# Hybrid decoder layer on eight cores: the compression of the value blocks ahead of the score rows

**Profile.** How to read it: one execution, slowest core, us unless ns; L and a number is a source line. 1 busy time by engine, 2 the same in 40 slices (tenths; PEclk the granted TensorE clock), 3 DMA queues, 4 the chain that set the end, 5 groups by cost and what they waited for, 6 DMA issues and landing times.

```text
span 394.6 us, 4912 instructions; the slowest of 8 cores (392.0 to 394.6 us)
## 1 busy us (share of the span) xinstructions
PE 348.5 (88%) x1801; PEld 287.6 (73%) x1801; DVE 279.6 (71%) x460; ACT 222.8 (56%) x309; POOL 79.6 (20%) x86
## 2 busy tenths in 40 slices
PE   0998999799948999978879999999799789888994
PEld 0787887667948998866748777878588557666773
DVE  1698530999799624479789759448795777787794
ACT  2474401220433237696788648568786786866881
POOL 1010041930056201566653101000020000000000
PEclk9999999999986999999989999999899999999998
DMA  7999834679021033000289998956979999999951
GB/s 187 318 327 300 295 138 152 172 109 191 17 108 53 2 108 107 2 0 4 105 256 323 333 277 244 332 206 166 261 194 264 318 316 323 327 334 316 336 200 53
DMA packets 24552, 79.67 MB, mean 202 GB/s; under 512 B 4007, under 2 KB 5431, under 8 KB 24528
## 3 DMA queue, kind: packets, MB, share of 16 engines
q1 hardware_dynamic: 23488, 76.21, 62.5%
q0 software_dynamic: 1040, 3.15, 3.6%
HBM read 78.88 MB, written 0.76 MB: 202 GB/s over the span
## 4 chain that ended last, share of the span: by engine, by line
PE 45%; issue 28%; DMA 10%; DVE 7%; POOL 4%; ACT 4%; SPq 0%; DVEq 0%; POOLq 0%; ACTq 0%
PE ps L349 9%; PE ps L350 9%; PE ps L351 9%; DMA raw<-in_wk 4%; PE ps L551 3%; DMA gain_post<-in_mix_post_g 3%; DMA raw<-in_memT 2%; PE ps L645 2%; PE ps L625 2%; PE ps L572 2%; PE ps L711 2%; DVE cm_k L1420 1%; PE ps L723 1%; POOL p_win L499 1%; PE ps L724 1%
## 5 line engine op out<-in xcount | busy, mean ns | idle before, releaser
L1280 DVE TENSOR_TENSOR w_l<-raw,w_h 128x1024 fp32r<-128x1024 f32 x60 | 71.9, 1229 | 16.8 <-ACT w_h L992 16.4
L992 ACT ACTIVATE w_h<-raw 128x1024 fp32r<-128x1024 f32 x62 | 63.5, 1054 | 10.4 <-DMA raw<-in_w 7.5
L1278 DVE SCALAR_TENSOR_TENSOR w_l<-raw,sm,w_h 128x1024 fp32r<-128x1024 f32 x40 | 49.7, 1282 | 11.9 <-ACT w_h L990 11.8
L990 ACT ACTIVATE w_h<-raw,sm 128x1024 fp32r<-128x1024 f32 x40 | 45.2, 1150 | 15.7 <-DMA raw<-in_w 12.8
L551 PE MATMUL ps<-mT,raw 128*128 128x256 f32 x128 | 30.6, 398 | 10.6 <-DMA raw<-in_wk 10.5
L551 PEld LDWEIGHTS ps<-mT,raw 128*128 128x128 f32 x128 | 25.1, 199 | 15.2 <-DMA raw<-in_wk 10.9
L520 POOL TENSOR_TENSOR rsb<-ssb,half_neg 128x1 f32<-128x1 f32 x3 | 1.7, 563 | 155.0 <-DVE ssb L1580 155.0
L349 PE MATMUL ps<-w_h,aT_h 128*128 128x512 f32 x76 | 30.9, 406 | 2.0 <-DVE w_l L1278 1.7
L349 PE MATMUL ps<-w_h,hidT_h 128*128 128x512 f32 x64 | 25.7, 402 | 6.1 <-DVE hidT_l L1622 4.0
L350 PE MATMUL ps<-w_l,aT_h 128*128 128x512 f32 x76 | 29.7, 391 | 0.0
L351 PE MATMUL ps<-w_h,aT_l 128*128 128x512 f32 x76 | 29.6, 390 | 0.0
(11 more groups left out here) (280 smaller groups left out, 837.2 us busy)
## 6 DMA issues: line engine op xcount, KB each, us to landing
raw<-in_w SPq DMA_DIRECT2D x64, 512.0 KB, 12.0
raw<-in_in_t SPq DMA_DIRECT2D x10, 512.0 KB, 13.0
raw<-in_wk SPq DMA_DIRECT2D x8, 512.0 KB, 13.8
raw<-in_xT SPq DMA_DIRECT2D x8, 512.0 KB, 13.2
raw<-in_wout SPq DMA_DIRECT2D x8, 512.0 KB, 7.7
raw<-in_wv SPq DMA_DIRECT2D x8, 512.0 KB, 9.6
raw<-in_wq SPq DMA_DIRECT2D x8, 512.0 KB, 9.5
raw<-in_wo SPq DMA_DIRECT2D x8, 512.0 KB, 8.6
```

The source lines that it names most:

```text
L990: A(w_h[s][:, :], src, ACT.Copy, scale=smc(gain, k)).then_inc(hi_done, 1)
L992: A(w_h[s][:, :], src, ACT.Copy).then_inc(hi_done, 1)
L1278: V.scalar_tensor_tensor(low, src, smc(gain, k), high.bitcast(F32), ALU.mult, ALU.subtract).then_inc(lo_done, 1)
L1280: V.tensor_tensor(low, src, high.bitcast(F32), ALU.subtract).then_inc(lo_done, 1)
```

**Old kernel.**

| what | value |
|---|---|
| time, median of 3 runs | 410.18 us (396.92 to 411.74) |
| time of the profiled execution | 396.46 us |
| its span, slowest core | 394.6 us (cores 392.0 to 394.6) |
| TensorE matmul, busy | 348.5 us, 88% |
| VectorE, busy | 279.6 us, 71% |
| ScalarE, busy | 222.8 us, 56% |
| GpSimd, busy | 79.6 us, 20% |
| granted TensorE clock by core, mean | 0.972 to 0.977 |

**Computes.**

```python
def compress(kv, pos, w1, w2):
    B, S = kv.shape[0], kv.shape[1]
    nc = (S - CMP_LEN) // CMP_STRIDE + 1
    idx = jnp.arange(nc)[:, None] * CMP_STRIDE + jnp.arange(CMP_LEN)[None, :]
    blocks = kv[:, idx] + pos[None, None, :, None, :]
    flat = blocks.transpose(0, 1, 3, 2, 4).reshape(B, nc, N_KV, CMP_LEN * HEAD_DIM)
    return jax.nn.gelu(flat @ w1) @ w2
...
    kc = compress(k_c, ck_pos, ck_w1, ck_w2)
    vc = compress(v_c, cv_pos, cv_w1, cv_w2)
...
        lc = (jnp.einsum('bqgrd,bcgd->bqgrc', qb, kc).astype(jnp.float32)
              + bias_tab[rel_bucket(dist_c)].transpose(0, 2, 3, 1)[None])
        pc = masked_softmax(lc, (dist_c >= 0)[:, None, None, :])
        oc = jnp.einsum('bqgrc,bcgd->bqgrd', pc.astype(vc.dtype), vc)
```

**Modification.** TensorE's program takes the four `cv` products together ahead of score row 0; until now one stood behind each of the rows 0, 2 and 3, and the last behind the pointwise product of the convolution. ScalarE's program takes the GELU of the values ahead of the first exponential, behind the copies of the value tiles, where it had stood behind the four exponentials and four copies. What is computed is the same.

```diff
@@ TensorE
             pe.wait_ge(k_lod, 2)
             pe.wait_ge(k_lop, 2)
             pe.wait_ge(v_lo, 6)
+            for i in range(4):
+                compress_hidden(1, i)
             score_row(0, 0)
-            compress_hidden(1, 0)
             pe.wait_ge(v_lo, NT)
             score_row(0, 1)
             pe.wait_ge(cp["gelu"], 1)
...
             last.then_inc(cp["kc"], 1)
             score_row(0, 2)
-            compress_hidden(1, 1)
...
             last.then_inc(cv["pool"], 1)
             score_row(0, 3)
-            compress_hidden(1, 2)
             pe.wait_ge(cv["silu"], 2)
...
             last.then_inc(cv["pw"], 1)
-            compress_hidden(1, 3)
@@ ScalarE
+            gelu(1)
             exp_row(0, 0)
             exp_row(0, 1)
...
                 A(mix_h[:, 2 + m, :], ps[:, 7, (2 + m) * P:(3 + m) * P], ACT.Copy).then_inc(cv["pw_h"], 1)
-            gelu(1)
```

**Predicted.** It took a chain across TensorE, VectorE, ScalarE and GpSimd to bound the changed stretch: transposition 5.8 us later, less 1.7 us given back, makes 4.1 us on a median of 410.2, so 414.3 us, range 399 to 417.

**After the run.** Slower: a run takes 1.8% more time than it did.

The kernel with the change took 407.62 us (median of 4 runs, 404.09 to 411.85), against 404.01 us before (median of 4, 396.92 to 411.74). Two of the four executions of either kernel have cores with a lowered clock and take longer; without them, 397.4 us (396.92, 397.85) stand against 404.6 us (405.05, 404.09), a ratio of 1.0181 with an interval of 1.0108 to 1.0253: the change made the kernel slower by about 7 us. Whether that is more or less than 2% the interval leaves open.

The account below looks back on a forecast made before the run.

Parts of the forecast that it names:

- The main cause of the loss: Ahead of score row 0: the four compression products, until now filler in the chain's waits, delay row 0 by 7.8 us.
- What the rows win without filler: Score rows 0 to 3: without filler, row 3 starts about 5.7 us behind row 0, at 165.1 us.
- The products ahead of row 0: On TensorE before row 0: four products of 1.95 us, 7.8 us, move its start from 151.6 to about 159.4 us.
- no wait for the fourth piece of weights: Value products: piece asked for at about 153.6 us lands 3.7 us later, at 157.3, as the third product ends.
- the 1.7 us given back: Behind the rows: 1.28 us table reload before an exponential and some 0.4 us of TensorE's GELU wait both go.
- 6.0 us from row 3 to its transposition: Chain behind row 3's start: 6.0 us as before, so transposition at 171.1 us, 5.8 us later than before.
- a lower clock as a possible extra of a microsecond or two: TensorE in the thinner stretch: a lower clock could add a microsecond or two, not counted in the 4.1 us.
- It passed to the end: From attention to kernel end: the 4.1 us pass through, since output weight loads are released by attention score rows.
- the way to 408.5 us: After the attention: a later wait not hanging on it swallows the delay, only the 1.7 us stay; no own chance given.

**Why the prediction was right in direction and too small.**

The forecast was 4.1 us more than before, within 2%. The change cost 7.2 us (404.6 against 397.4 us, ratio 1.0181), and 6.3 us in the stretch that it touches; with an interval of 1.0108 to 1.0253 it stays open whether the loss is within 2%. The forecast time of 414.3 us started from a median of 410.2 us before; the median with the change was 407.6 us. That it lies in the stated 399 to 417 us says little, since that range had to hold two groups of runs 14 us apart.

**The main cause of the loss was named rightly.** The four products that compress the value blocks had been filler between and behind the first four score rows. Ahead of the first row nothing hides them. With the change's wait for weights taken away, row 0 started 7.06 us behind the last value product, where it had followed at once; with two products ahead instead of four it started 3.49 us behind. The stage, from the last value product to the first weighting of a window row, grew from 19.5 to 25.8 us with all four products ahead, and from 19.5 to 21.1 us with two.

**What the rows win without filler: right in sum, not in kind.** I counted 2.0 us won between row 0 and row 3. The trace shows 2.0 us up to the fourth exponential (10.6 to 8.6 us). But with only two products ahead the rows won the same 2.0 us, and the stretch behind them took 9.0 us as before. The two products behind row 3 and behind the pointwise product had stood in the way of nothing; moving them could only cost.

**The products ahead of row 0: 7.8 us forecast, 8.3 us measured, from two errors of opposite sign.** I took 1.95 us for each product, but back to back they take 7.06 us for the four. And I counted no wait for the fourth piece of weights, by a landing time of 3.7 us read in the kernel before. With the change this piece is asked for while the one before it is under way; it takes 4.1 to 4.8 us to land, and TensorE waits for the weights, 1.18 us in one core. Against the 7.06 us without a wait, the last two pieces together cost 0.8 to 1.6 us over the cores. That the two errors nearly cancel is luck.

**The step that failed: the 1.7 us given back.** The prediction said that the removed reload of the exponential's table (1.28 us) and a short wait of TensorE for the GELU (0.4 us) shorten the stretch behind the rows by 1.7 us. That stretch hardly became shorter: 9.0 us from the fourth exponential to the first window weighting before, 8.5 to 9.1 us with the change. Three things make the difference.

- The switch of the table was worth 1.45 us, not 1.7: with the values' GELU replaced by a copy in the kernel before, the stage fell by that much. With the products moved and the GELU left where it was, the part from row 0 on took 18.7 to 19.2 us instead of the 17.2 to 17.8 us of the change.
- GpSimd took 0.3 us of it. Without filler the rows follow each other so closely that GpSimd still weights row 2 when row 3 is ready; it starts on row 3 1.59 us behind the start of the fourth exponential instead of 1.29 us. The wait for the GELU was removed, and a wait for GpSimd stands in its place: the product of the compressed values starts 3.75 us behind that exponential instead of 3.80, where with the copy in place of the GELU in the kernel before it starts 3.45 us behind it. The prediction had taken 6.0 us from row 3 to its transposition from the kernel before; in core 7 it became 6.4 us.
- TensorE's clock took 0.7 to 1.3 us of it. With its filler gone TensorE stood idle for 3.4 us before the first key tile, and the granted clock fell from 1.00 to 0.50, that is from 2.4 to 1.2 GHz, in all six cores read. The window rows that decide when the next exponential can start ran with 0.49 us for a matmul instead of 0.32. When 12 matmuls of no use filled the gap, the clock stayed at 1.00 and the part from row 0 on took 16.45 us instead of 17.2 to 17.8. The prediction had named a lower clock as a possible extra of a microsecond or two and had left it out of the sum.

The Trainium skill, in "TensorE: Matmul & The Clock Gate", section "What's actually happening", says that the throttled state is the default and that activity releases it. The trace agrees: 0.50 granted behind the idle stretch, 1.00 with the added matmuls in it.

**It passed to the end: right in the main.** With two products ahead the stage grew by 1.5 us and the spans of the cores at full clock by 1.5 us (392.2 ± 0.9 against 390.7 ± 0.8). With the products moved and the GELU left in place the stage grew by 7.3 to 8.4 us and the spans by 6.8 us. With the change itself the stage grew by 6.3 us, the spans of six cores of the profiled execution by 5.5 us (399.0 against 393.5). In the two larger cases the spans grew by about 1 us less than the stage, which is within the errors of these means; a later wait may swallow a small part, but the way to 408.5 us that the prediction named, in which all of the delay is swallowed, did not open. That the slowest core lost 7.2 us, a little more than the stage, goes with a wider spread of the spans, 394.4 to 402.1 us instead of 392.0 to 394.6. On another chip the kernel before spread as widely, 384.6 to 395.1 us over its cores at full clock, so nothing shows that the change widened it.

The sum as it should have read: 7.1 for the products, 1.3 for the weights, -2.0 for the rows, -1.5 for the table, +0.3 for GpSimd, +1.1 for the clock: 6.3 us. The weights and the clock are means over the six cores, and the terms come from different kernels.

**What to carry to other kernels.**

Independent work of an engine that stands between the links of a chain costs it only what does not fit into the waits, here about 1.0 us each for two products and nothing for the other two; ahead of the chain it costs its full length. Before moving it, ask of each piece what it delays where it stands, ask whether what it feeds is needed sooner (here the GELU's result was not), and price it by its back-to-back time. When one wait is removed, look for the engine that comes second there. Where filler is taken away, look at the gap that it leaves on TensorE: its clock may fall and slow exactly the work behind the gap. And a landing time read from one order of loads is not safe for another: the same 512 KB piece took 3.5 to 3.8 us before and 4.1 to 4.8 us when it was asked for sooner behind the piece ahead of it, though it took 3.6 us in one core of the kernel with the filled gap. What sets it was not tested.

**What the runs showed of the hardware.**

- Within or right behind 3.4 us without a matmul the granted clock fell to 0.50, in all six cores read; the kernel before has a wait of 2.1 us on TensorE in the same stage and the core shown stays at 1.00 through it.
- Added matmuls of no use, 2.84 us of them in that gap, took 0.7 to 1.3 us off the critical part; the rows ahead of them took 8.6 us with and without them.
- A table load of ScalarE took 1.28 us in the trace, and a pair of switches (to the GELU and back) cost the stage 1.45 us, so that most of one of the two was hidden. The Trainium skill, in "ScalarE: Activation LUTs", section "What ACT_TABLE_LOAD costs", gives 1283 ns for the load, with which the trace agrees, and about 1380 ns more for a drain at each switch. This trace shows no such drain: the load of the window exponential follows directly on the copy ahead of it, and the exponential starts right behind the load (174.57 + 1.28 = 175.85, start at 175.86).
